# Value products of the older unit ahead of the next transposes in each attention step

## What was changed

In each step the block with the value products of unit s-3 is moved in front of the block with the transposes of unit s-2. Nothing else is different: conditions, waits and instructions are the same, and so are the programs of the other engines.

```diff
@@ -1183,17 +1183,6 @@
                             for side, cols, q, k, start, stop in u["s"]:
                                 ins = mm(bank[:, 2 * (n % 2) + side, cols], q, k, start, stop, loose=True)
                             ins.then_inc(scored, 1)
-                        if 2 <= s <= len(us) + 1:
-                            u = us[s - 2]
-                            n = ub + u["n"]
-                            pe.wait_ge(scaled, n + 1)
-                            if n >= 1:
-                                pe.wait_ge(turned_out, n)
-                            for side in range(2):
-                                for b in range(u["nb"]):
-                                    ins = pe.transpose(bank[:, 4 + side, P * b:P * b + P],
-                                                       probs[:, n % 3, side, P * b:P * b + P], c_("ident"))
-                            ins.then_inc(turned, 1)
                         if s >= 3:
                             u = us[s - 3]
                             n = ub + u["n"]
@@ -1207,6 +1196,17 @@
                                 ins = mm(bank[part, 6 + og % 2, cols], v, probsT[:, n % 2, side, block_],
                                          start, stop, loose=True)
                             ins.then_inc(pv_made, 1)
+                        if 2 <= s <= len(us) + 1:
+                            u = us[s - 2]
+                            n = ub + u["n"]
+                            pe.wait_ge(scaled, n + 1)
+                            if n >= 1:
+                                pe.wait_ge(turned_out, n)
+                            for side in range(2):
+                                for b in range(u["nb"]):
+                                    ins = pe.transpose(bank[:, 4 + side, P * b:P * b + P],
+                                                       probs[:, n % 3, side, P * b:P * b + P], c_("ident"))
+                            ins.then_inc(turned, 1)
                         if behind is not None:
                             behind(s)
```

## The computation

```python
s = jnp.einsum('bqgrd,bkgd->bgrqk', qb, kb).astype(jnp.float32) * (d ** -0.5)
p = masked_probs(s, mask, sink)        # softmax: exp(s - max) / sum
o = jnp.einsum('bgrqk,bkgd->bqgrd', p.astype(vb.dtype), vb)
```

## The kernel as it stood

| | |
|---|---|
| median of 3 runs | 3380.79 us |
| the profiled execution, its own time | 3381.07 us |
| its span, first to last instruction | 3379.3 us |
| tensor engine busy | 97% of the span |
| vector engine busy | 44% |
| scalar engine busy | 20% |
| mean granted clock of the tensor engine | 0.986 |

### One profiled run, no edit

How to read it: one execution, slowest core, us unless ns; L and a number is a source line. 1 busy time by engine, 2 the same in 40 slices (tenths; PEclk the granted TensorE clock), 3 DMA queues, 4 the chain that set the end, 5 groups by cost and what they waited for, 6 DMA issues and landing times.

```text
span 3379.3 us, 36977 instructions
## 1 busy us (share of the span) xinstructions
PE 3268.4 (97%) x14532; PEld 2095.5 (62%) x14532; DVE 1471.6 (44%) x2922; ACT 681.3 (20%) x1418; POOL 148.9 (4%) x106
## 2 busy tenths in 40 slices
PE   8999999999999999999999999999999999999998
PEld 3446345333433575765865888857467478578887
DVE  2352114212113746736644554355484475254533
ACT  2132111000002415413121000032361331210000
POOL 4400010000000100000000000000000000000000
PEclk9998998999999999999999999999999999999999
DMA  6120634999997121020221222212202112222221
GB/s 245 35 74 26 224 125 158 410 409 409 409 408 277 44 87 51 26 87 32 75 88 63 88 88 96 100 50 81 81 1 88 56 57 100 69 76 86 88 93 69
DMA packets 118636, 433.43 MB, mean 128 GB/s; under 512 B 13120, under 2 KB 13888, under 8 KB 117696
## 3 DMA queue, kind: packets, MB, share of 16 engines
q1 hardware_dynamic: 114768, 417.91, 33.2%
q10 hardware_dynamic: 3696, 13.16, 1.0%
HBM read 427.87 MB, written 3.15 MB: 128 GB/s over the span
## 4 chain that ended last, share of the span: by engine, by line
PE 86%; DVE 6%; DMA 4%; ACT 2%; DVEq 1%; issue 1%; POOL 0%; ACTq 0%; SPq 0%
PE bank L619 83%; DMA ring<-in_stream 2%; PE bank L1194 2%; DMA arena<-in_stream 2%; DVE arena L2188 1%; DVE arena L2213 1%; DVE arena L2210 0%; DVEq L2187 0%; DVE arena L2238 0%; DVE bank L2179 0%; DVE bank L2175 0%; ACT arena L1604 0%; ACT arena L1532 0%; ACT arena L1569 0%; DVE arena L2205 0%
## 5 line engine op out<-in xcount | busy, mean ns | idle before, releaser
L619 PE MATMUL bank<-arena 128*128 128x256 f32 (+14 forms) x5448 | 945.5, 385 | 23.5 <-ACT arena L1569 3.7
L619 PEld LDWEIGHTS bank<-arena 128*128 128x128 f32 (+4 forms) x5448 | 606.3, 172 | 317.2 <-issue 197.8
L619 PE MATMUL bank<-h,ring 128*128 128x256 f32 (+1 forms) x2000 | 672.9, 490 | 3.0 <-ACT rstd L1614 1.7
L619 PEld LDWEIGHTS bank<-h,ring 128*128 128x128 f32 x2000 | 382.8, 193 | 262.2 <-issue 229.7
L619 PE MATMUL bank<-arena,ring 128*128 128x256 f32 (+2 forms) x1888 | 514.4, 426 | 5.1 <-DVE y L1893 3.5
L619 PEld LDWEIGHTS bank<-arena,ring 128*128 128x128 f32 (+1 forms) x1888 | 336.2, 186 | 166.7 <-issue 122.8
L619 PE MATMUL bank<-ring,arena 128*64 128x512 f32 (+2 forms) x1184 | 285.9, 606 | 22.4 <-ACT arena L1415 11.4
L619 PE MATMUL bank<-y,ring 128*128 128x256 f32 (+1 forms) x800 | 253.9, 473 | 1.5 <-DVE y L1974 1.5
L619 PE MATMUL bank<-y,arena 128*128 128x256 f32 (+1 forms) x1032 | 231.8, 381 | 0.0
L1752 POOL TENSOR_TENSOR sq<-sq 128x512 f32<-128x512 f32 (+1 forms) x62 | 79.1, 1276 | 3163.0 <-ACT sq L1396 3163.0
L619 PEld LDWEIGHTS bank<-ring,arena 128*64 128x64 f32 (+2 forms) x1184 | 90.5, 140 | 205.3 <-issue 158.6
(11 more groups left out here) (298 smaller groups left out, 2443.3 us busy)
## 6 DMA issues: line engine op xcount, KB each, us to landing
ring<-in_stream SPq DMA_DIRECT2D x629, 512.0 KB, 4.5
arena<-in_stream SPq DMA_DIRECT2D x168, 512.0 KB, 12.7
x<-in_xT ACTq DMA_DIRECT2D x1, 2048.0 KB, 10.9
arena<-in_memT ACTq DMA_DIRECT2D x2, 1024.0 KB, 6.5
outT<-h ACTq DMA_DIRECT2D x8, 256.0 KB, 2.1
arena<-in_ctxT ACTq DMA_DIRECT2D x1, 1024.0 KB, 5.1
y<-in_inv ACTq DMA_DIRECT2D x1, 1024.0 KB, 4.7
memory_kv<-arena ACTq DMA_DIRECT2D x1, 1024.0 KB, 3.9
```

The source lines that it names most:

```text
L619: ins = pe.matmul(out, lhsT, rhs, start=start, stop=stop, skip_group_check=loose)
```

## Expected

The tensor engine, busy 97% of the span, was taken as the bound. Terms of -1.8 (section 0), -1.6 (section 1), +1.6 (section ends) and +4.2 (cross attention) sum to +2.4 us on 3381.07: 3383.5 us, range 3376 to 3393.

## Timing with the edit

New time over old: 1.0015, so close to no change.

The changed kernel takes 3387.24 us, the median of 20 runs (3380.48 to 3390.24); the kernel before, in 20 runs beside it, 3382.06 us. The ratio is 1.0015 with a 95% interval of 1.0010 to 1.0021: 5.2 us slower, between 3.4 and 7.1. The profiled execution took 3387.96 us with a span of 3386.1 us, 6.8 us over the span of before.

What follows compares the result with a forecast made beforehand.

Steps and rivals of the forecast that it cites:

- low stretches in new places: Sign in the changed profile that would show the prediction wrong: the granted clock low where it was not before.
- Section 0, -0.9 a layer: Windowed attention: two fillers a layer start earlier, -1.2 us, less +0.3 near the section's end; -1.8 in all.
- the 0.59: Section 0: value products no longer stand between late transposes and a filler, which starts 0.59 us earlier, twice a layer.
- Section 0 ends without it, since T waits longer there: Section 0's end: lacks the pattern of closely spaced last transposes, so no end cost like that of sections 1 and 2.
- Section 1 without its end, -0.8: Compressed and selected attention: less vector engine waiting for scores, longer 512-key steps; -0.8 us a layer, -1.6 in all.
- its end, +0.4: Section 1's last two steps: no scores cover the copy; +0.5 at the low clock, 0.3 at full, 0.4 taken.
- Section 2, +0.4: Latent attention: 0 except its end, where no scores cover the copy, put at +0.4 us a layer.
- The cover: Section 2: scores of 2.19 us hide the copy and handover of 1.03; without it, 512-key steps cost 0.16 us each.
- Cross attention, +2.1: Section 3: transposes, copy, value products, next transposes take 2.29 us a turn against steps of 2.20; +2.1 a layer, +4.2 in all.
- the total idle time at that place is the same: Section 1's long wait: idle time unchanged, so a clock gain of 5.4 us for two layers was left out.
- rival 2: Section 1's long wait: value products split the gap and the clock stays up in both layers; 3378.1 us, chance 0.17.
- rival 4: Over 0.2% slower: late copies bind 256-key units, 3394 us; a new low-clock stretch adds up to 3.4 us; chance 0.18.

Runs made afterwards that it cites:

- w2: Whole change plus 2 to 4 extra short matmuls a step at the ends of sections 0 to 2, 4 before section 1's long wait; 3381.43 us, 0.9995 against before.
- w1: Kernel before plus 2 to 4 extra short matmuls a step at the ends of sections 0 to 2, 16 before section 1's long wait; 3382.44 us, ratio 1.0000.
- h3: Whole change plus one extra matmul a step at the ends of sections 0 to 2, six before section 1's long wait; 3374.08 us, 0.9981 against before.
- h4: Kernel before, old order, plus one extra matmul a step at the ends of sections 0 to 2, six before section 1's long wait; 3371.45 us, ratio 0.9973.
- h2: New order in sections 0 and 1 only, no extra matmuls, against the kernel before; 3382.80 us, ratio 1.0002.
- h1: New order in sections 0 and 1, one extra matmul a step at ends of sections 0 to 2, six before section 1's long wait; 3369.08 us, 0.9964 against before.

## Review

### Why the prediction came out right in kind and short in size

It said 3383.5 within 3376 to 3393, and most likely a change within 0.2%; it was 3387.24 in 20 runs, +0.15%, which twenty runs a side do tell from nothing. The sign was right, and so was the cross attention as the main cost; the sum of +2.4 was short by 2.8 us. It lies that near in part by luck: the order's terms were 1.2 to 1.9 us too slow in sum, and the clock, an estimated +3.7 to +4.2, was left out. One of its own signs of being wrong came true, "low stretches in new places": the ends of section 0 in layer 0 and of section 1 in layer 1.

**Section 0, -0.9 a layer.** The mechanism held in part: the pace is 2.16, and the filler stands directly behind the late T. At the full clock it measured -0.91 (w2 - w1) and -1.31 to -1.37 (h3 - h4; h2 against before in layer 0). By T's starts in h2 against before, the -1.4 is made of other parts than forecast. The first stretch that runs into a filler gives the 0.59. The four steps with a filler give 0.20 each (4.75 to 4.55), a term that the prediction did not have. From T(8) on nothing is won (12.9 us in both): there the value products wait for the copy in three turns of 1.93 or 1.94 us, where 1.87 were worked out and two of the three steps took 1.63 and 1.73. So the second 0.59 is used up at the section's end, which was put down for +0.3 alone. What did not hold either is a side remark on its end, "Section 0 ends without it, since T waits longer there". T did wait there for the scaling, as the timeline of the kernel before shows:

```profile
1168.24 0.44 PE L1194 MATMUL bank<-cst,arena 128*128 128x128 f32 x2 [0.70 <-DVE arena L2210]
...
1169.55 0.20 PEld L1194 LDWEIGHTS bank<-cst,arena 128*128 128x128 f32 x2 [0.75 <-DVE arena L2210]
1169.56 0.44 PE L1194 MATMUL bank<-cst,arena 128*128 128x128 f32 x2 [0.51 <-DVE arena L2210]
...
1170.84 1.16 PEld L619 LDWEIGHTS bank<-h,ring 128*128 128x128 f32 x6 [0.17 <-issue]
```

In the changed kernel the value products' loads wait for the copy instead, 0.89 and 0.88 us, in turns of 1.5 and 1.6 us:

```profile
1167.39 0.44 PE L619 MATMUL bank<-arena 128*64 128x128 f32 x4 [0.47 <-ACT arena L1579]
...
1168.86 0.20 PEld L619 LDWEIGHTS bank<-arena 128*64 128x64 f32 x4 [0.89 <-ACT arena L1579]
...
1170.46 0.30 PEld L619 LDWEIGHTS bank<-arena 128*64 128x64 f32 x4 [0.88 <-ACT arena L1579]
1170.47 0.70 PE L619 MATMUL bank<-arena 128*64 128x128 f32 x4 [0.48 <-ACT arena L1579]
1171.09 3.06 PEld L619 LDWEIGHTS bank<-h,ring 128*128 128x128 f32 x8 [0.33 <-issue]
```

The order costs next to nothing there, the projection starts at 1171.09 instead of 1170.84; but it starts at the low clock, with 0.38 us for a weight load (3.06 for eight), twice the 0.19 of before (six in 1.16).

**Section 1 without its end, -0.8, and its end, +0.4.** 3.24 us for a turn of 512 keys where the prediction worked out 3.23, and T(3) 1.03 us later behind T(0), as forecast. Together -0.4 were forecast; -0.23 to -0.63 (w) and -0.25 (h) were measured. Right, with the clock held. At the clock that the section really gets, the four kernels with the new order there are as long as the three with the old one in layer 0 (-1.2 against -1.1 us on the mean) and longer in layer 1 (+1.9 against +0.1).

**Section 2, +0.4.** +0.1 to +0.2 (h3 - h4 and w2 - w1). The cover held: the steps of 512 keys are 3.74 or 3.75 us in both orders. The end costs half of the forecast or less.

**Cross attention, +2.1.** +1.88 to +1.90 in the four kernels with this order there (+1.8 in the pairs with equal extra work), a turn of 2.29 as worked out. The 0.3 us that were added as a guess (the first weight loads) are not there: T(0) to T(7) takes 15.99 us (1761.55 to 1777.54), against 16.0 without the guess. Behind T(7) 0.06 us are won and not 0.15; the prediction's own 2.5 and 2.3 would have been 0.2.

**So, for two layers, the order's terms were -1.8, -0.8, +0.8 and +4.2, and at the full clock they measure -1.8 to -2.6, -0.5 to -0.9, +0.2 to +0.4 and +3.5 (+3.8 without extra work), +0.5 to +1.2 in all.**

**The step that failed is the clock, taken as no term.** The prediction held that "the total idle time at that place is the same" and left the clock out of the sum; a new low stretch stood only as an addition to the rival of a slower kernel. Two things happened that it had as rivals. The stretches at the long wait are halved, and V(2) splits the gap there, as its rival 2 had it; that the one makes the other is argued. And at the ends new ones appear, 15 us more, the mechanism of rival 4's last sentences without its ring over 2.16 us in the 256-key units: between the fillers the step is 2.16 as before, and the ring binds only at 1.93, at the end of section 0. Together that is an estimated +3.7 to +4.2 us by the table above. With the order's +0.5 to +1.2 the sum would have been +4.2 to +5.4, and +5.2 was measured. In the profile pair itself it is 10 us more of low clock, +4.6, beside the same order terms: 5.1 to 5.8 against +5.7. Both sums hang on the one price, so that they come out so well is no proof of it.

The Trainium skill (page "TensorE: Matmul & The Clock Gate", section "A second HAM failure mode: psum-queue depth-cycling") says that short idle times between groups of matmuls, as bank after bank is cycled through, can make the clock go down and up again. This trace agrees in part at the end of section 0: the matmuls stand idle for 0.47, 0.65 and 0.48 us ahead of short groups, and the granted clock is 0.50 for 6.8 us from 1169.3 on. But the kernel before has idle times of 0.70 and 0.51 us at the same place and keeps the full clock, so idle times of this size alone do not decide it. The prediction weighed the rule on single gaps only, against the idle time of one place, and not the pattern at each end.

**What stays open.** Why the end of section 0 in layer 0 is at the low clock in some executions (0, 3.4 or 6.8 us with the new order, 0 or 3.4 with the old) is not settled; seven profiles give a tendency, no rule. Idle time at the ends doesn't differ much (5.30 us busy of 6.80 with 50 matmuls against 5.61 with 54), and which part of it decides was not tried apart. That idle time at the ends brings the low clock is argued from h1 and h4, where filling it removed the stretches; that the new order brings more of them is argued from four profiles against three. Whether a different filling would do is open too. Why a step with a filler got 0.20 us shorter was not tried either.

### What to carry to other kernels

Where work is moved between a producer and its consumer on one in-order engine, write down the new ring (here T, copy, V, next T) and compare it with each stage's pace: it gave 2.29 and 3.23 us where 2.29 and 3.24 were measured. Do it for the short steps at a stage's start and end too: there the ring cost most. A wait that gets filled has gained nothing until the next wait is named: 46 us less of waits for the scaling came with 63 us more for a copy.

An order can be right in one stage and wrong in the next; here it pays in section 0 and, at a held clock, a little in section 1, it costs in the cross attention, and a condition on the section keeps the one without the other. Look for the low clock at the end of each stage before and after any reordering, and compare two orders only at the same clock; a few cheap matmuls in the idle times gave 10.7 us, four times the 2.4 that the order in sections 0 and 1 was worth beside them (h4, h1).

### What the runs showed of the hardware that was not expected

- One matmul a step at the ends and six before T(3) take 10.7 us off the kernel before (h4), two to four a step and sixteen before T(3) nothing (w1), with the same low clock in both (0 us): the extra work has to fit the idle time. In w1 section 0 of layer 0 is 2.0 us longer, in h4 0.25.
- The low clock came in stretches of 3.4 or 6.8 us in the attention, also where the tensor engine is shown as busy for 6.3 of 6.8 us. A microsecond at the low clock cost 0.43 to 0.49 us at the end of section 0, where half the clock could cost 0.5 at most; elsewhere it was less regular.
- The same program differs by 14 us from run to run (3373.73 to 3387.68 over 24 runs of the kernel before). With almost no low clock in the attention of their profiles h1 stays within 3367.57 to 3370.17 (5 runs) and h4 within 3369.43 to 3372.77 (6 runs); but w1, with none either, spreads over 7.7 us (11 runs), and h3 over 13 (12 runs).
- In a step that the tensor engine paces, the order of the same matmuls was worth 0.20 us: 4.75 us with transposes, value products, filler, and 4.55 with value products, transposes, filler.
